# Query-head norms by transposes and row sums on ScalarE, with the weight splits one slot later

**Trace summary.** The page is one execution under the profiler, slowest core; times in us unless marked ns, Lnnn a source line. Parts: engine busy times, 40 slices in busy tenths (PEclk is TensorE's granted clock), DMA queues, the critical chain, the costliest instruction groups (busy, mean ns, idle before and its releaser), DMA issues.

```text
span 1633.3 us, 23688 instructions
## 1 busy us (share of the span) xinstructions
PE 1594.1 (98%) x9384; PEld 1544.4 (95%) x9384; DVE 1046.8 (64%) x1620; ACT 662.2 (41%) x1068; POOL 81.1 (5%) x50
## 2 busy tenths in 40 slices
PE   6999899999999999999999999999999999999998
PEld 5999889989999999999999888798999999999998
DVE  5433665776775587477654666677677747756764
ACT  4532224453343244144332666555424414423431
POOL 3000100000000000000122221000000000000000
PEclk9999999999999999999999999999999999999999
DMA  4122002222222122212223211031231221221222
GB/s 139 52 65 53 26 26 66 60 70 62 69 76 78 58 72 85 71 52 72 84 69 91 56 41 39 12 91 53 65 89 54 84 71 52 72 84 52 78 78 77
DMA packets 197293, 108.11 MB, mean 66 GB/s; under 512 B 5536, under 2 KB 195104, under 8 KB 197184
## 3 DMA queue, kind: packets, MB, share of 16 engines
q1 hardware_dynamic: 195520, 104.61, 22.8%
q0 software_dynamic: 288, 1.57, 0.3%
q10 hardware_dynamic: 1376, 0.42, 0.1%
HBM read 99.51 MB, written 3.15 MB: 63 GB/s over the span
## 4 chain that ended last, share of the span: by engine, by line
PE 92%; DVE 4%; ACT 1%; issue 1%; DMA 1%; ACTq 0%; DVEq 0%
PE unit_ps L574 15%; PE unit_ps L576 14%; PE unit_ps L575 14%; PE unit_ps L875 13%; PE unit_ps L876 13%; PE unit_ps L877 13%; PE unit_ps L1042 2%; PE misc_ps L1009 1%; PE misc_ps L574 1%; PE misc_ps L576 1%; PE misc_ps L575 1%; PE unit_ps L769 1%; DMA w_raw<-in_ab_w_in 1%; DVE w_lo L1491 1%; DVE negmax L1979 1%
## 5 line engine op out<-in xcount | busy, mean ns | idle before, releaser
L875 PE MATMUL unit_ps<-h_pair,w_hi 128*128 128x384 f32 x1232 | 412.9, 335 | 6.8 <-ACT t L1350 4.4
L877 PE MATMUL unit_ps<-h_pair,w_lo 128*128 128x384 f32 x1232 | 411.6, 334 | 0.0
L876 PE MATMUL unit_ps<-h_pair,w_hi 128*128 128x384 f32 x1232 | 411.6, 334 | 0.0
L574 PE MATMUL unit_ps<-pair_b,w_hi 128*128 128x384 f32 x960 | 322.8, 336 | 7.2 <-DVE w_lo L1491 5.0
L576 PE MATMUL unit_ps<-pair_b,w_lo 128*128 128x384 f32 x960 | 320.9, 334 | 0.0
L575 PE MATMUL unit_ps<-pair_b,w_hi 128*128 128x384 f32 x960 | 320.8, 334 | 0.0
L875 PEld LDWEIGHTS unit_ps<-h_pair,w_hi 128*128 128x128 f32 x1232 | 231.2, 188 | 9.5 <-ACT t L1350 5.7
L876 PEld LDWEIGHTS unit_ps<-h_pair,w_hi 128*128 128x128 f32 x1232 | 231.3, 188 | 0.0
L877 PEld LDWEIGHTS unit_ps<-h_pair,w_lo 128*128 128x128 f32 x1232 | 231.2, 188 | 0.0
L574 PEld LDWEIGHTS unit_ps<-pair_b,w_hi 128*128 128x128 f32 x960 | 180.2, 188 | 9.4 <-DVE w_lo L1491 6.3
L1127 ACT ACTIVATE w_hi<-w_raw 128x1024 fp32r<-128x1024 f32 (+3 forms) x83 | 78.7, 948 | 255.3 <-PE unit_ps L576 193.2
(11 more groups left out here) (255 smaller groups left out, 2045.9 us busy)
## 6 DMA issues: line engine op xcount, KB each, us to landing
w_raw<-in_w_gate SPq DMA_DIRECT2D x22, 512.0 KB, 3.9
w_raw<-in_w_up SPq DMA_DIRECT2D x22, 512.0 KB, 5.2
w_raw_more<-in_w_gate SPq DMA_DIRECT2D x22, 512.0 KB, 3.9
w_raw_more<-in_w_up SPq DMA_DIRECT2D x22, 512.0 KB, 5.2
w_raw<-in_w_down SPq DMA_DIRECT2D x24, 384.0 KB, 3.5
w_raw_more<-in_w_down SPq DMA_DIRECT2D x24, 384.0 KB, 3.5
w_raw<-in_ab_w_in SPq DMA_DIRECT2D x16, 512.0 KB, 4.0
w_raw<-in_c_w_in SPq DMA_DIRECT2D x12, 512.0 KB, 3.9
```

Source lines behind the costliest of these rows:

```text
L574: pe.matmul(out, w_hi, m_hi, start=start, stop=False)
L875: pe.matmul(out, hi, m_hi, start=starts and k == 0, stop=False, skip_group_check=True)
L876: pe.matmul(out, hi, m_lo, start=False, stop=False, skip_group_check=True)
L877: last = pe.matmul(out, lo, m_hi, start=False, stop=k == HK - 1, skip_group_check=True)
```

**Old kernel.**

| what | us |
|---|---|
| median of 3 runs (1631.54 to 1636.36) | 1635.52 |
| the profiled execution's own time | 1636.16 |
| its span in the profile | 1633.3 |
| TensorE busy in the span | 1594.1 (98%) |
| VectorE busy | 1046.8 (64%) |
| ScalarE busy | 662.2 (41%) |

**Task.**

```python
def c_mixer(x, norm_g, w_in, qn_g, kn_g, w_out):
    h = rms_norm(x, norm_g)
    q, k, v = jnp.split(h @ w_in, [...], axis=-1)        # 8 query heads, 2 key and 2 value heads of 128
    q = rms_norm(q.reshape(b_, s_, ATTN_HEADS, HEAD_DIM), qn_g)
    k = rms_norm(k.reshape(b_, s_, KV_HEADS, HEAD_DIM), kn_g)
    ...
    q = apply_axial_rope(q, ang_row, ang_col)
    k = apply_axial_rope(k, ang_row, ang_col)
    ...                                                  # softmax(q k / sqrt(128)) v, for each batch by itself
    return x + o @ w_out
```

**Modification.** For query heads, the square of all 768 columns on ScalarE and the six matmuls against a column of ones give way to six transposes of the unscaled head on TensorE, into two banks, and six squares of 128 columns on ScalarE that sum along the row. The key heads stay as they were. In slots after a query unit: the square was in slot 0, sums and root and reciprocal in slot 2; now transposes and squares are in slot 1, the root in slot 2, the reciprocal in slot 3. `PREP_SLOT`, the slot of the weight splits, goes from 2 to 3. New waits order the use of the score bank 0.

```diff
+    else:
+        _put(_at + 1, "query_sums", _i)
+        _put(_at + 2, "query_root", _i)
+        _put(_at + 3, "query_scale", _i)
...
-PREP_SLOT = {n: 2 for n, (kind, _, _) in enumerate(C_UNITS) if kind in "qo"}
+PREP_SLOT = {n: 3 for n, (kind, _, _) in enumerate(C_UNITS) if kind in "qo"}
...
+            def queries_turned(i):
+                pe.wait_ge(unit_read, reads(BASE["c"] + UNIT_OF[i]))
+                if i > KVH:
+                    pe.wait_ge(q_summed, i - KVH)
+                if i >= KVH + 2:
+                    pe.wait_ge(s_exp, HEAD_STEPS * (i - KVH - 1))
+                for m in (*range(SEQ // P, TT), *range(SEQ // P)):
+                    bank, at_column = (0, (m - SEQ // P) * P) if m >= SEQ // P else (3, m * P)
+                    last = pe.transpose(misc_ps[:, bank, at_column:at_column + P], T[2 + i % 2][:, m * P:(m + 1) * P], ident)
                 last.then_inc(colsum_done, 1)
...
             def attention_scores(j):
...
+                if j % HEAD_STEPS == 0:
+                    pe.wait_ge(q_summed, min(h + 2, AH))
...
+            def query_sums(i):
+                act.wait_ge(colsum_done, CHAIN["qk"] + i + 1)
+                for m in (*range(SEQ // P, TT), *range(SEQ // P)):
+                    bank, at_column = (0, (m - SEQ // P) * P) if m >= SEQ // P else (3, m * P)
+                    last = act.activation(T[1][:, m * P:(m + 1) * P], misc_ps[:, bank, at_column:at_column + P], ACT.Square,
+                                          accum_out=q_sums[:, i % 2, m:m + 1])
+                last.then_inc(q_summed, 1)
+            def query_root(i):
+                g = CHAIN["qk"] + i
+                act.wait_ge(inv_done, g - 1)
+                act.wait_ge(q_summed, i - KVH + 1)
+                act.activation(root[:, g % 2, :], q_sums[:, i % 2, :], ACT.Sqrt,
+                               bias=cols[:, COL["eps_sum"]:COL["eps_sum"] + 1]).then_inc(root_done, 1)
...
-                if slot % 8 == 0 and j in UNIT_OF:
+                if slot % 8 == 0 and j in UNIT_OF[0:KVH]:
                     act.wait_ge(unit_read, reads(BASE["c"] + j))
                     head_evacuate(UNIT_OF.index(j), BASE["c"] + j)
```

More of the change, by code:

```diff
@@ L229 @@
             _put(_at + 12 + _r, "softmax", _j * HEAD_STEPS + _r)
-    _put(_at + 2, "sums", _i)
     if _kind == "k":
+        _put(_at + 2, "sums", _i)
         _put(_at + 5, "broadcast", _i)
+    else:
+        _put(_at + 1, "query_sums", _i)
+        _put(_at + 2, "query_root", _i)
+        _put(_at + 3, "query_scale", _i)
     _put(_at + (6 if _kind == "k" else 4), "turn", _i)
     _put(_at + 8, "split", _i)
-SLOTS = max(max(PLAN), 8 * len(C_UNITS) + 2) + 1
-PREP_SLOT = {n: 2 for n, (kind, _, _) in enumerate(C_UNITS) if kind in "qo"}
+SLOTS = max(max(PLAN), 8 * len(C_UNITS) + 3) + 1
+PREP_SLOT = {n: 3 for n, (kind, _, _) in enumerate(C_UNITS) if kind in "qo"}
 FREE_SLOT = [1 - (BASE[f"gate_up{_l}0"] - 1) % 2 for _l in range(2)]
@@ L295, in trunk_kernel @@
         expsum = at("expsum", [2, 2], fresh(32))
+        q_sums = at("q_sums", [2, TT], fresh(64))
         assert place[0] <= nc.sbuf_usable_end, (place[0], nc.sbuf_usable_end)
@@ L429, in trunk_kernel @@
         silu_done, prod_done, act_hi, act_lo = sem("silu_done"), sem("prod_done"), sem("act_hi"), sem("act_lo")
+        q_summed = sem("q_summed")
         qk_sq, turn_landed, turn_scaled, rope_gained = sem("qk_sq"), sem("turn_landed"), sem("turn_scaled"), sem("rope_gained")
@@ L1005, in head_sums @@
                 pe.wait_ge(qk_sq, i + 1)
-                bank = 3 if QK[i][1] == "q" else 0
                 pe.wait_ge(root_done, CHAIN["qk"] + i)
                 for m in range(TT):
-                    last = pe.matmul(misc_ps[:, bank, 2 * m:2 * m + 2], T[1][:, m * P:(m + 1) * P], ones[:, :],
+                    last = pe.matmul(misc_ps[:, 0, 2 * m:2 * m + 2], T[1][:, m * P:(m + 1) * P], ones[:, :],
                                      start=True, stop=True)
+                last.then_inc(colsum_done, 1)
+            def queries_turned(i):
[7 more added lines that the diff above has]
+                    last = pe.transpose(misc_ps[:, bank, at_column:at_column + P], T[2 + i % 2][:, m * P:(m + 1) * P], ident)
                 last.then_inc(colsum_done, 1)
@@ L1049, in between @@
                         head_sums(i)
+                    elif what == "query_sums":
+                        queries_turned(i)
                     elif what == "broadcast":
@@ L1405, in head_root @@
                 act.wait_ge(inv_done, g - 1)
[L1406 to L1412, removed]
+                act.activation(root[:, g % 2, :], misc_ps[:, 0, 0:2 * TT:2], ACT.Sqrt, scale=1.0 / HD,
+                               bias=cols[:, COL["eps"]:COL["eps"] + 1]).then_inc(root_done, 1)
+            def query_sums(i):
[11 more added lines that the diff above has]
+                               bias=cols[:, COL["eps_sum"]:COL["eps_sum"] + 1]).then_inc(root_done, 1)
             def head_hi(i):
@@ L1465, in _ @@
                         head_root(i)
+                    elif what == "query_sums":
+                        query_sums(i)
+                    elif what == "query_root":
+                        query_root(i)
                     elif what == "split":
@@ L1944, in evacuate_half @@
                     if i >= 2:
-                        dve.wait_ge(qk_sq, i - 1)
+                        if i - 2 < KVH:
+                            dve.wait_ge(qk_sq, i - 1)
+                        else:
+                            dve.wait_ge(colsum_done, CHAIN["qk"] + i - 1)
                         dve.wait_ge(qk_cos, i - 1)
@@ L2006, in _ @@
                 for what, i in PLAN.get(slot, ()):
-                    if what == "sums":
+                    if what in ("sums", "query_scale"):
                         head_inverse(i)
```

**Forecast.** The prediction took TensorE to bound the kernel in the attention projection. It summed 1635.5 - 5 (norm sums) + 27 (waits) + 2 (transposes' wait) to about 1659 us and named 1658 us, between 1641 and 1668.

**After the run.** The edit cost 2.2% of the run time.

The changed kernel took 1672.44 us (median of 4, 1671.78 to 1675.24) where the kernel before took 1635.94 us beside it: 1.022 times as long, 95% interval 1.0205 to 1.0234, or 36.5 us slower. The forecast was 1658 us in a range of 1641 to 1668: slower was right, the size was too small.

What follows compares the result with a forecast made beforehand.

Steps and rivals of the forecast that it cites:

- The wait: TensorE's product with the values: the later split stalls seven units about 3.5 us, the first head 2.5; together 27 us.
- The forecast chain: Slot 3: after the exponential, high part 1.05 us, low part 1.50 us more; the result's low part comes 4.0 us later.
- The norm sums: Query heads on TensorE: twelve passes of 1.42 us become six transposes of about 0.8; gain some 5 us for eight.
- the transposes' wait: Transposes of a query head waiting for the last exponential of the head before: may add 2 us.
- The step that failed: TensorE in the attention projection hardly idles, so what shortens its work is gained whole, what makes it wait lost whole.

**Why the prediction was right in direction and too small.**

The main cause of the measured outcome is the place of the weight split (a raw weight is cut into a high part on ScalarE and a low part on VectorE) in the two engines' program order. Each unit of the projection has eight slots, which all engines walk through in order. At the end of slot 3, the place that the change gave it, the split stands behind the first score step's exponential and in front of the low part of the result that TensorE's next product needs. TensorE waited there eight times, 24.8 us in all (0.6 us before the change), and around the end of each wait its granted clock fell to half for a while: one minus the granted clock, summed over the attention projection, is 13.6 us, 12.3 us of it while TensorE was busy (0.0 before the change). With the split back in slot 2 and the rest of the change kept the kernel took 1633.6 us; with the split in slot 3 and nothing else of the change it took 1678.3 us, against 1636.2 us before.

- **The wait.** The forecast chain was exponential, high part, low part, half evacuation, low part of the result, then TensorE's product. It came in this order. The forecast was seven waits of 3.5 us and 2.5 us at the first head, together 27 us. Measured were eight waits of 24.8 us in all, seven of them 3.0 to 4.1 us long, and 2.4 us at the first head: 27.2 us. A single wait was mostly 3.0 us and not 3.5; 0.27 us of that is the low part, which took 1.23 us and not the 1.50 us of the row it was taken from. The eighth, of 2.7 us, was not counted: after all scores are over the last split stands behind the high part of the result instead of an exponential. The two errors cancel, so that the total came out right is in part luck.
- **The norm sums.** The forecast gain of 5 us less 2 us for the transposes' wait is 3 us. With the split out of the way the change gained 2.6 us, so the net was right, again partly by luck, for both its parts were larger: the passes of a head became shorter by 0.78 us (1.42 to 0.64), 6.2 us for eight, and some 3 us were lost again to idle time ahead of transposes and scores.
- **The step that failed.** The forecast said that what makes TensorE wait is lost whole, and priced each wait at its own length. The clock was missing: the trace before showed 1.00 throughout the projection, where TensorE's longest wait was 1.5 us, and nothing was added for what 3 us of idle time do to it. At each such wait the granted clock fell to 0.50; 1.70 us were withheld at one wait followed in the trace and 13.6 us over the eight, 12.3 us of it from work. With seven of the waits filled with twelve useless matmuls each the granted clock stayed at 1.00 and the time fell from 1672.4 to 1661.4 us.

The forecast's own terms add up to 1659.5 us, and 1658 us was named. The sum with the missing term: 24.8 + 2.4 + 0.9 (one wait of the transposes) + 1.4 (0.26 to 0.32 us ahead of the transposes of five heads) of idle time, 12.3 for the clock, less 6.2 for the shorter passes, gives 35.6 us; 36.5 us were measured.

The Trainium skill, in "TensorE: Matmul & The Clock Gate" (section "Terms"), prices throttled time by the part of the clock withheld, that is, half of the time spent at half clock. The runs agree with it roughly: by that rule the eight drops cost 13.6 us, and with seven of the waits filled and no drop left the kernel took 11.1 us less, although the transposes waited 1.3 us longer there.

**What to carry to other kernels.**

Moving an item that is off the critical path by one step can put it between two links of a chain: look at what it will stand behind and in front of on each in-order engine, not at how much room the engine has on average (VectorE was busy for 129.58 of 215 us of this phase before the change). Where the busiest engine will be made to wait for some microseconds again and again, price the clock after the wait as well as the wait; here that was nearly half as much again. A step counts only as a place in an engine's order of instructions: put at the head of the later step instead of its end, the split stood in its old order, and the kernel took 1633.5 us.

**What the hardware did that was not expected.**

Idle gaps of equal length did not have equal effects. In the old kernel with the late split the first 3.00 us gap left the clock at 1.00 (the matmuls after it took 1.10 us) and the next gap of 3.00 us was followed by a clock of 0.50 for three whole stretches of 2 us in a row. In the changed kernel a gap of 3.01 us cost some 3.4 us at half clock, and a gap of 2.73 us lowered the clock too; with the other waits filled the same 2.73 us gap at the end did not. So the price of such a wait is an average over repetitions: 13.6 us for eight in one kernel, 18.8 us in the other, and another execution of the latter was 6.7 us shorter at a higher mean clock (0.990 instead of 0.984). What decides each case was not separated by these runs.
